# Handing the second block of indexer sums to GpSimd in a hybrid decoder step

## The chip, the cores and the metric

The kernel runs on 1 core of one Trainium2 chip. The metric is the device time of one execution in microseconds (us), from the chip's own clock; of several executions the median is given. Profiles are single executions taken by the hardware profiler. The engines are called by their usual names: PE (TensorE, matrix products), DVE (VectorE), ACT (ScalarE), POOL or GpSimd, and SP, whose queue issues most DMAs.

## The reference

One layer of a decoder is computed for a prompt of 4096 tokens and for 8 decode sequences of 8 new tokens with 1024 past keys each. Three groups of attention heads run side by side: A, a dilated sliding window; B, sparse attention over keys that an indexer selects; C, attention into 256 memory tokens. A common projection comes before and a common output projection behind them.

What matters here is B. For each query the indexer scores every earlier key and keeps the best 256; attention then runs over those alone:

```python
dots  = jnp.einsum('nthd,nsd->ntsh', qi, ki) * IDX_DIM ** -0.5
score = jnp.einsum('ntsh,nth->nts', jax.nn.relu(dots), wi) * IDX_HEADS ** -0.5
score = jnp.where(admissible[None], score, -jnp.inf)
_, sel = lax.top_k(score, topk)
# ... softmax(q . k[sel]) v[sel]
```

There are 8 indexer heads of width 64. A query's score of a key is thus a sum of eight terms, each a weight of the query and head (`wi`) times the relu of a product. All data are f32.

## The kernel before

The program is a row of stages on the one core: the projections, window and memory attention (A and C) of the prompt, sparse attention of the prompt (`attend_sparse`), all attention of the decode sequences (`attend_sampled`), and the output projection. The change is in the two named stages.

`attend_sparse` works on 32 tiles of 128 queries. A tile t has 128(t+1) keys, cut into chunks of 512 (`n_chunks`); two chunks are a block of 1024, called `big` in the code (the last block may be narrower). Three tiles are in work at a time:

- tile t is attended. For each of 6 heads n and each chunk g (a slot), PE makes 512 scores in one of four PSUM banks `SC`, and DVE adds the mask (`bias`), takes the minimum and frees the bank (`biased`, line 1123). ACT makes the exponentials (line 1041), PE turns them (line 1000), ACT copies them out of PSUM (line 1049), and PE multiplies them with the values (line 1010).
- tile t+1 is searched for its 256 best keys: DVE counts eight times how many scores lie above a threshold (line 1190, one pass over all keys of the tile), and between the counts moves the threshold by a chain of operations on a few columns of `col` (lines 1193 to 1215). A mask, a top-8, a replacement and the new bias end the search (lines 1220 to 1234), and `finish` signals `picked`. These are the 14 parts of `part`.
- tile t+2 is indexed. An item is one head h and one chunk c: PE multiplies (line 983) into one of the same four `SC` banks, ACT writes the relu into one of three buffers `relu` of 1024 columns (line 1058). When a block of a head is whole, DVE does `X = relu * iw + X` (`add_index`, line 1156; for head 0 the constant `ties` takes the place of X, line 1153). This is called a sum below.

The order is written out by hand. All four engines walk the same loop over slots (n, g), and `index_share` and `parts_here` lay the items of tile t+2 and the parts of the search of tile t+1 evenly over the slots of tile t. Each engine runs its instructions strictly in that order, and semaphores do the rest: `s_ready` (PE made a bank), `relu_done`, `idx_added` (DVE made a sum), `s_biased`. PE may be four banks ahead of whoever empties them, and ACT's relu number j waits until sum j-3 has freed its buffer. GpSimd only clears a tile in this stage. SP loads the queries of later tiles, stores results, and copies pages for the decode stage.

`attend_sampled` starts by loading, for each of the 8 sequences, the indexer keys (`ikn`, line 1461) and later the memory keys and values (`ck`, `cv`, lines 1467 and 1468); PE waits for each sequence on a semaphore of its own (`i_in[n]`, `c_in[n]`).

Of the kernel before, what the change touches and what calls it, by code (L numbers as in the profile page):

```python
# [27 lines left out]
ALU = mybir.AluOpType  # L28
# [3 lines left out]
P = 128  # L32
# [715 lines left out]
def attend_sparse(nc, ins, outs, scr):  # L748
# [62 lines left out]
    for t in range(NT):  # L811
        first_item.append(first_item[-1] + (8 * n_chunks(t) if t >= 2 else 0))
        first_sum.append(first_sum[-1] + (8 * ((n_chunks(t) + 1) // 2) if t >= 2 else 0))

# [14 lines left out]
    with ExitStack() as ctx:  # L829
# [3 lines left out]
        def sem(name):  # L833
# [38 lines left out]
        s_ready, relu_done, idx_added, s_biased, max_ready = (  # L872
            sem(n) for n in ("s_ready", "relu_done", "idx_added", "s_biased", "max_ready"))
# [5 lines left out]
        @block.gpsimd  # L879
        def _(pool):  # L880
            pool.memset(bq[:, :, :, :], 0.0).then_inc(cleared, 1)

        @block.sync
        def _(sp):
# [55 lines left out]
            for t in range(NT):  # L940
                if t + 4 < NT:
                    sp.wait_ge(s_ready, ring["I", t + 2, 8 * n_chunks(t + 2) - 1] + 1)
                    sp.wait_ge(idx_added, first_sum[t + 3])
                    index_queries(t + 4)
                if t + 2 < NT:
                    sp.wait_ge(s_ready, ring["B", HEADS * t + 5, n_chunks(t) - 1] + 1)
                    queries(t + 2)
                if t:
                    store(t - 1)
                if 4 <= t < 4 + NSEQ:  # L950
                    sp.wait_ge(const_in, 128)
                    sort_pages(t - 4)
# [80 lines left out]
        def _(act):  # L1033
# [17 lines left out]
            def relus(t, k):  # L1051
                h, big, c = index_items(t)[k]
                w, r = width(t, c), ring["I", t, k]
                j = first_sum[t] + 8 * big + h
                if j >= 3:
                    act.wait_ge(idx_added, j - 2)
                act.wait_ge(s_ready, r + 1)
                act.activation(relu[:, j % 3, 512 * (c % 2):512 * (c % 2) + w], SC[r % 4][:, 0:w], ACT.Relu, scale=0.5)\  # L1058
                    .then_inc(relu_done, 1)

            def statistic(t, i):
                L = P * (t + 1)
                if i == 0:
                    act.wait_ge(idx_added, first_sum[t + 1])
# [40 lines left out]
        def _(dve):  # L1105
# [36 lines left out]
            def add_index(t, k):  # L1142
                h, big, cc = index_items(t)[k]
                if cc != min(2 * big + 1, n_chunks(t) - 1):
                    return
                a, b = 1024 * big, min(1024 * (big + 1), P * (t + 1))
                j = first_sum[t] + 8 * big + h
# [4 lines left out]
                if h == 0:  # L1152
                    dve.scalar_tensor_tensor(x, r, w, ties[:, a:b], ALU.mult, ALU.add).then_inc(idx_added, 1)
                else:
                    dve.wait_ge(idx_added, j)
                    dve.scalar_tensor_tensor(x, r, w, x, ALU.mult, ALU.add).then_inc(idx_added, 1)  # L1156
# [172 lines left out]
def attend_sampled(nc, ins, outs, scr):  # L1329
# [51 lines left out]
    with ExitStack() as ctx:  # L1381
# [34 lines left out]
        i_in = [sem(f"i_in{n}") for n in range(NSEQ)]  # L1416
        c_in = [sem(f"c_in{n}") for n in range(NSEQ)]
# [19 lines left out]
        def _(sp):  # L1437
# [22 lines left out]
            for n in range(NSEQ):  # L1460
                sp.dma_start(ikn[:, n, :, :], by_partition(scr["page_i"], n, PAGES)).then_inc(i_in[n], 16)
# [4 lines left out]
            for n in range(NSEQ):  # L1466
                sp.dma_start(ck[:, n, :, :], by_partition(ins["cache_mem_k"], n, 2)).then_inc(c_in[n], 16)
                sp.dma_start(cv[:, n, :, :], by_partition(ins["cache_mem_v"], n, 2)).then_inc(c_in[n], 16)
# [20 lines left out]
        def _(pe):  # L1489
# [14 lines left out]
            def turn_index(n):  # L1504
                pe.wait_ge(i_in[n], 16)
# [672 lines left out]
```

## Time and profile before

| | us |
|---|---|
| median of 3 executions | 6894.01 (6893.06 to 6899.02) |
| profiled execution, its own time | 6855.58 |
| its span, first to last instruction | 6853.8 |
| PE busy (share of the span) | 6011.2 (88%) |
| DVE busy | 3647.1 (53%) |
| ACT busy | 2846.6 (42%) |
| POOL busy | 91.9 (1%) |
| granted PE clock, mean over the span | 0.947 |

Busy times are sums over all stages. The stage of the change lies from about 2603 to 6014 us, and its rows differ much from the mean. An engine's wait in the profile is the idle time just before an instruction, put down to what ended last before it; idle time of an engine that is not the bottleneck costs nothing. The granted clock is a share of the full 2.4 GHz; 0.50 is the lower level of 1.2 GHz.

### The profile page before, as it was taken

Reading aid. Unit: us, or ns where it says so; the run is one execution under the profiler, and the core shown is the slowest. Engines: PE = TensorE matmul, PEld = TensorE weight load, DVE = VectorE, ACT = ScalarE, POOL = GpSimd, SP = SyncE. Lnnn points to the kernel's source line nnn. Section 1 sums busy time; section 2 is a strip of 40 time slices with the busy share of each in tenths; the row PEclk is TensorE's granted clock in tenths of the full one; section 3 lists DMA queues with packets and bytes.
Section 4 is the critical chain, followed back from the end, with each engine's and each line's share of the span. In section 5 each row is a group of like instructions: output and inputs, shape, how many; then the busy total and the mean of one; then the engine's idle time right before and its main releaser. Section 6 shows DMA issues by size and latency. Waiting matters only on the chain. (4 is left out here: it accounts for less than half of the span.)

```text
span 6853.8 us, 78452 instructions
## 1 busy us (share of the span) xinstructions
PE 6011.2 (88%) x25717; PEld 3541.6 (52%) x25717; DVE 3647.1 (53%) x9535; ACT 2846.6 (42%) x6063; POOL 91.9 (1%) x172
## 2 busy tenths in 40 slices
PE   5999999999899985778888888888888888987998
PEld 2444444444666763445555555555555555643444
DVE  1111111111555556888877877777777767353554
ACT  1222222221444553455555555555555555421332
POOL 0000000000000010000000000000000000000000
PEclk8999999999999997899999999999999999888999
DMA  3111111111500003110000000000000000032443
GB/s 125 43 53 43 53 43 53 43 53 43 139 30 27 33 28 88 37 36 27 19 12 12 6 12 6 6 6 6 6 6 6 6 3 4 2 128 90 154 153 124
DMA packets 215242, 301.89 MB, mean 44 GB/s; under 512 B 38114, under 2 KB 169890, under 8 KB 213730
## 3 DMA queue, kind: packets, MB, share of 16 engines
q1 hardware_dynamic: 202514, 256.85, 11.7%
q0 software_dynamic: 12368, 40.71, 1.6%
q8 instruction: 168, 2.75, 0.2%
q14 instruction: 192, 1.57, 0.1%
HBM read 189.98 MB, written 120.08 MB: 45 GB/s over the span
## 5 line engine op out<-in xcount | busy, mean ns | idle before, releaser
L453 PE MATMUL t_zp<-t_w,t_xT 128*128 128x512 f32 (+1 forms) x3696 | 1442.6, 551 | 42.5 <-DVE t_w L406 42.5
L983 PE MATMUL p_SC<-p_ikT,p_iq 128*128 128x512 f32 (+3 forms) x2272 | 1117.6, 598 | 214.1 <-DVE p_mc L1123 213.8
L1010 PEld LDWEIGHTS p_OP<-p_bv,p_PT 128*128 128x128 f32 x6336 | 876.7, 202 | 587.1 <-ACT p_PT L1049 284.3
L1058 ACT ACTIVATE p_relu<-p_SC 128x512 f32<-128x512 f32 (+3 forms) x1136 | 633.7, 565 | 1074.6 <-PE p_SC L983 940.4
L453 PEld LDWEIGHTS t_zp<-t_w,t_xT 128*128 128x128 f32 x3696 | 662.2, 192 | 778.1 <-issue 735.2
L1010 PE MATMUL p_OP<-p_bv,p_PT 128*128 128x64 f32 x6336 | 871.5, 281 | 148.0 <-ACT p_PT L1049 147.9
L974 PE MATMUL p_SC<-p_bkT,p_bq 128*128 128x512 f32 (+3 forms) x1728 | 884.5, 595 | 34.4 <-DVE p_mc L1123 34.1
L983 PEld LDWEIGHTS p_SC<-p_ikT,p_iq 128*128 128x128 f32 x2272 | 439.8, 202 | 779.5 <-issue 423.3
L1123 DVE CUSTOM_DVE_ANT_0 p_S<-p_SC,p_bias 128x512 f32<-128x512 f32 (+3 forms) x864 | 554.4, 645 | 401.9 <-PE p_SC L974 328.9
L1156 DVE SCALAR_TENSOR_TENSOR p_X<-p_relu,p_iw,p_X 128x1024 f32<-128x1024 f32 (+7 forms) x546 | 608.5, 1114 | 220.5 <-ACT p_relu L1058 213.5
L288 ACT ACTIVATE t_z<-t_zp,t_rstd 128x512 f32<-128x512 f32 (+1 forms) x231 | 146.7, 635 | 1309.6 <-PE t_zp L453 1309.6
L1049 ACT ACTIVATE p_PT<-p_TP 128x512 f32<-128x512 f32 (+3 forms) x864 | 481.3, 557 | 445.2 <-PE p_TP L1000 444.1
L1000 PE MATMUL p_TP<-p_ident,p_S 128*128 128x128 f32 x3168 | 531.3, 290 | 104.3 <-ACT p_S L1041 103.9
L1190 DVE TENSOR_SCALAR_CACHE_REDUCE p_Y<-p_X,p_col 128x384 bf16<-128x384 f32 (+29 forms) x240 | 609.6, 2540 | 1.0 <-issue 0.3
L710 ACT ACTIVATE w_S<-w_S,w_o 128x256 f32<-128x256 f32 (+1 forms) x704 | 338.8, 482 | 416.8 <-DVE w_o L676 416.8
L1041 ACT ACTIVATE p_S<-p_S,p_negm 128x1024 f32<-128x1024 f32 (+7 forms) x480 | 476.2, 992 | 14.9 <-DVE p_mjunk L1129 14.9
L2054 PE MATMUL f_zp<-f_w,f_mixT 128*128 128x512 f32 x1056 | 472.0, 606 | 0.0
L1000 PEld LDWEIGHTS p_TP<-p_ident,p_S 128*128 128x128 f32 x3168 | 404.8, 163 | 126.6 <-ACT p_S L1041 122.3
L685 DVE COPY w_PT<-w_TP 128x512 f32<-128x512 f32 (+1 forms) x352 | 226.7, 644 | 263.3 <-PE w_TP L620 263.1
L638 PEld LDWEIGHTS w_OP<-w_v,w_PT 128*128 128x128 f32 x2052 | 250.6, 191 | 158.6 <-DVE w_PT L685 158.6
L2054 PEld LDWEIGHTS f_zp<-f_w,f_mixT 128*128 128x128 f32 x1056 | 203.8, 196 | 245.8 <-issue 245.8
L386 DVE COPY t_qT<-t_tp 128x512 f32<-128x512 f32 (+1 forms) x132 | 81.4, 654 | 447.7 <-PE t_tp L439 446.6
(250 smaller groups left out, 5307.3 us busy)
## 6 DMA issues: line engine op xcount, KB each, us to landing
scr_qkT<-t_qT SPq DMA_DIRECT2D x33, 960.0 KB, 3.7
scr_part<-w_o POOLq DMA_DIRECT2D x96, 198.0 KB, 2.2
f_part<-scr_part SPq DMA_DIRECT2D x32, 594.0 KB, 4.8
t_x<-in_x_prompt SPq DMA_DIRECT2D x32, 512.0 KB, 3.6
f_gate<-scr_gate SPq DMA_DIRECT2D x32, 512.0 KB, 7.6
f_x<-in_x_prompt SPq DMA_DIRECT2D x32, 512.0 KB, 3.3
out_y_p<-f_y POOLq DMA_DIRECT2D x32, 512.0 KB, 6.5
p_iq<-scr_qkT SPq DMA_DIRECT2D x120, 128.0 KB, 2.9
```

The source lines that it names most:

```text
L453: mm = pe.matmul(zp[(NZ * p + c) % 2][:, 0:n], xT[:, p, k, :], w[:, k, a:a + n], start=(k == 0), stop=(k == KD - 1))
L974: pe.matmul(bank(ring["B", n, g])[:, 0:w], bq[:, t % 2, n % HEADS, :], bkT[:, 512 * g:512 * g + w], start=True, stop=True).then_inc(s_read ...
L983: pe.matmul(bank(ring["I", t, k])[:, 0:w], iq[:, t % 2, h, :], ikT[:, 512 * c:512 * c + w], start=True, stop=True).then_inc(s_ready, 1)
L1000: mm = pe.transpose(TP[m % 2][:, b, :], S[:, n % 3, c0:c0 + P], ident[:, :])
L1010: mm = pe.matmul(OP[n % 2][:, 0:HD], PT[:, m % 2, b, :], bv[:, 4 * g + b, s * HD:(s + 1) * HD], start=(g == 0 and b == 0), stop=(last and ...
L1041: act.activation(S[:, n % 3, a:b], S[:, n % 3, a:b], ACT.Exp, scale=-1.0, bias=negm[:, p:p + 1], accum_out=lparts[:, p, big:big + 1]).then ...
L1049: act.activation(PT[:, m % 2, 0:nb, :], TP[m % 2][:, 0:nb, :], ACT.Copy).then_inc(pT_ready, 1)
L1058: act.activation(relu[:, j % 3, 512 * (c % 2):512 * (c % 2) + w], SC[r % 4][:, 0:w], ACT.Relu, scale=0.5)\
L1123: dve.tensor_tensor_reduce(S[:, n % 3, cols], SC[r % 4][:, 0:w], bias[:, cols], -SCALE, -FAR, ALU.add, ALU.min, mc[:, p, g:g + 1]).then_in ...
L1156: dve.scalar_tensor_tensor(x, r, w, x, ALU.mult, ALU.add).then_inc(idx_added, 1)
L1190: link(dve.tensor_scalar(G[:, 0:L], X[:, t % 2, 0:L], c(W + 1), None, ALU.is_gt, ALU.add, accum_out=c(CNT)))
L2054: mm = pe.matmul(zp[2 * p + i][:, :], mixT[:, p, k * P:(k + 1) * P], w[:, k, i * 512:(i + 1) * 512], start=(k == 0), stop=(k == KD - 1))
```

## The change

The sums of the second block (`big == 1`, keys 1024 to 2047) of every indexed tile move from DVE to GpSimd, where each takes two instructions: the relu is multiplied by the weight in place, and then added to X. Items are put in another order, so that the first and second block of one head follow each other, and the third and fourth likewise (before, a whole block of all heads came before the next block). DVE and GpSimd count their sums on semaphores of their own (`idx_added`, `pool_added`), and whoever waited for sums waits for one or both. In the decode stage the eight semaphores for indexer keys and the eight for memory keys become two each, so that PE waits for the loads of four sequences at once.

```diff
@@ attend_sparse
+    def index_sums(t):
+        n = (n_chunks(t) + 1) // 2
+        return [(h, big) for two in range(0, n, 2) for h in range(8) for big in range(two, min(two + 2, n))]
+
     def index_items(t):
-        return [(h, big, c) for big in range((n_chunks(t) + 1) // 2) for h in range(8)
-                for c in range(2 * big, min(2 * big + 2, n_chunks(t)))]
+        return [(h, big, c) for h, big in index_sums(t) for c in range(2 * big, min(2 * big + 2, n_chunks(t)))]
...
+        for h, big in index_sums(t) if t >= 2 else ():
+            who = "pool" if big == 1 else "dve"
+            sum_users.append((who, 1 + sum(w == who for w, _ in sum_users)))
...
@@ gpsimd
+            for t in range(2, NT):
+                for k, (h, big, cc) in enumerate(index_items(t)):
+                    if big != 1 or cc != min(2 * big + 1, n_chunks(t) - 1):
+                        continue
+                    a, b = 1024 * big, min(1024 * (big + 1), P * (t + 1))
+                    j = sum_index(t, h, big)
+                    x, r = X[:, t % 2, a:b], relu[:, j % 3, 0:b - a]
+                    if h == 0:
+                        pool.wait_ge(iq_in[t % 2], 80 * (t // 2))
+                        pool.wait_ge(picked, t - 3)
+                    pool.wait_ge(relu_done, first_item[t] + k + 1)
+                    pool.tensor_scalar(r, r, iw[:, t % 2, h:h + 1], None, ALU.mult).then_inc(pool_added, 1)
+                    pool.wait_ge(pool_added, 2 * sum_users[j][1] - 1)
+                    pool.tensor_tensor(x, r, x if h else ties[:, a:b], ALU.add).then_inc(pool_added, 1)
@@ sync: before index_queries(t + 4)
-                    sp.wait_ge(idx_added, first_sum[t + 3])
+                    sp.wait_ge(idx_added, first_own["dve"][t + 3])
+                    if first_own["pool"][t + 3]:
+                        sp.wait_ge(pool_added, 2 * first_own["pool"][t + 3])
@@ scalar: relus (and likewise statistic, part 0)
-                    act.wait_ge(idx_added, j - 2)
+                    who, count = sum_users[j - 3]
+                    if who == "pool":
+                        act.wait_ge(pool_added, 2 * count)
+                    else:
+                        act.wait_ge(idx_added, count)
@@ vector: add_index
-                if cc != min(2 * big + 1, n_chunks(t) - 1):
+                if big == 1 or cc != min(2 * big + 1, n_chunks(t) - 1):
                     return
@@ attend_sampled
-        i_in = [sem(f"i_in{n}") for n in range(NSEQ)]
-        c_in = [sem(f"c_in{n}") for n in range(NSEQ)]
+        i_in = [sem(f"i_in{half}") for half in range(2)]
+        c_in = [sem(f"c_in{half}") for half in range(2)]
...
-                pe.wait_ge(i_in[n], 16)
+                pe.wait_ge(i_in[n // 4], 16 * 4)
...
-                    pe.wait_ge(c_in[n], 32)
+                    pe.wait_ge(c_in[n // 4], 32 * 4)
```

How the instructions stand on the engines, at three places. The first is DVE, in the slots in which tile 16 is searched (the pass over 128x2176) and tile 17 is indexed, from behind the start of the search to the first count. `p_S` rows are `biased`, `p_X` rows are sums. Before:

```order
L1123 ISA p_S,p_mc<-p_SC,p_bias 128x512
L1123 ISA p_mc 128x1
L1156 SCALAR_TENSOR_TENSOR p_X<-p_relu,p_iw,p_X 128x1024
L1123 ISA p_S,p_mc<-p_SC,p_bias 128x512
L1123 ISA p_mc 128x1
L1129 TENSOR_SCALAR p_mjunk,p_negm<-p_mc 128x4
L1156 SCALAR_TENSOR_TENSOR p_X<-p_relu,p_iw,p_X 128x1024
L1190 TENSOR_SCALAR p_Y,p_col<-p_X,p_col 128x2176
```

And of the changed kernel (line 1123 has become 1161, 1156 is 1194, 1190 is 1228):

```order
L1161 ISA p_S,p_mc<-p_SC,p_bias 128x512
L1161 ISA p_mc 128x1
L1161 ISA p_S,p_mc<-p_SC,p_bias 128x512
L1161 ISA p_mc 128x1
L1167 TENSOR_SCALAR p_mjunk,p_negm<-p_mc 128x4
L1194 SCALAR_TENSOR_TENSOR p_X<-p_relu,p_iw,p_X 128x1024
L1228 TENSOR_SCALAR p_Y,p_col<-p_X,p_col 128x2176
```

Of the two sums ahead of the first count one is gone, the other stands where it stood. The second place is DVE a little later, ahead of the second count of the same search. Before:

```order
L1123 ISA p_S,p_mc<-p_SC,p_bias 128x512
L1123 ISA p_mc 128x1
L1135 TENSOR_SCALAR p_ljunk,p_lsum<-p_lparts 128x2
L1140 RECIPROCAL p_linv<-p_lsum 128x1
L1156 SCALAR_TENSOR_TENSOR p_X<-p_relu,p_iw,p_X 128x1024
L1190 TENSOR_SCALAR p_Y,p_col<-p_X,p_col 128x2176
```

And of the changed kernel:

```order
L1161 ISA p_S,p_mc<-p_SC,p_bias 128x512
L1161 ISA p_mc 128x1
L1173 TENSOR_SCALAR p_ljunk,p_lsum<-p_lparts 128x2
L1178 RECIPROCAL p_linv<-p_lsum 128x1
L1228 TENSOR_SCALAR p_Y,p_col<-p_X,p_col 128x2176
```

The sum between the two counts is gone; it has moved to GpSimd. The third place is GpSimd in the same stage. Before, these rows are its clearing of `bq` and, right behind it, the first rows of the decode stage:

```order
L881 MEMSET p_bq 128x1536
L829 UNCONDITIONAL_BRANCH
L1428 UNCONDITIONAL_BRANCH
L1431 MEMSET d_qa 128x384
L1431 MEMSET d_qb 128x384
```

And of the changed kernel, at the start of tile 17, with the semaphores that each row waits for:

```order
L909 TENSOR_SCALAR p_relu<-p_relu,p_iw 128x1024 [waits p_relu_done,p_picked,p_iq_in1]
L911 TENSOR_TENSOR p_X<-p_relu,p_ties 128x1024 [waits p_pool_added]
L909 TENSOR_SCALAR p_relu<-p_relu,p_iw 128x1024 [waits p_relu_done]
L911 TENSOR_TENSOR p_X<-p_relu,p_X 128x1024 [waits p_pool_added]
L909 TENSOR_SCALAR p_relu<-p_relu,p_iw 128x1024 [waits p_relu_done]
L911 TENSOR_TENSOR p_X<-p_relu,p_X 128x1024 [waits p_pool_added]
```

GpSimd holds 192 such pairs in all, eight for each of the tiles 8 to 31: 136 pairs of 1024 columns (tiles 15 to 31), and eight each of 128, 256, and so on to 896 columns (tiles 8 to 14). Nothing else stands between them on that engine.

## Rows read from the trace of the kernel before

**Rows 1.** Busy time by engine, granted clock and DMA, while tiles 8 to 31 are indexed:
```profile
core 0: us, PE busy (x) PEld busy (x) DVE busy (x) ACT busy (x) POOL busy (x), PEclk, DMA share, GB/s
2906.00:5711.00 2805.00, 2432.93 (x11268) 1539.31 (x11267) 2145.96 (x4833) 1566.13 (x2827) 0.00 (x0) 0.95 0.04 11
```
**Rows 2.** Waits of PE in 2906:5711: us in total, times, longest us:
```profile
PE p_SC L983 <- DVE p_mc L1123: 174.3, 114, 3.7
PE p_OP L1010 <- ACT p_PT L1049: 107.5, 64, 5.3
PE p_TP L1000 <- ACT p_S L1041: 64.4, 67, 3.3
PE p_SC L974 <- DVE p_mc L1123: 24.8, 25, 2.0
```
**Rows 3.** Timeline, 3540:3572: start us, us, engine, line, tiles, idle before and releaser:
```profile
3546.04 1.28 DVE L1156 SCALAR_TENSOR_TENSOR p_X<-p_relu,p_iw,p_X 128x1024 f32<-128x1024 f32 x1 [0.17 <-ACT p_relu L1058]
...
3550.23 0.16 DVE L1203 TENSOR_TENSOR p_col<-p_col 128x4 f32<-128x4 f32 x1
...
3551.86 1.28 DVE L1156 SCALAR_TENSOR_TENSOR p_X<-p_relu,p_iw,p_X 128x1024 f32<-128x1024 f32 x1
...
3553.06 2.47 DVE L1190 TENSOR_SCALAR_CACHE_REDUCE p_Y<-p_X,p_col 128x2176 bf16<-128x2176 f32 x1
...
3558.55 0.69 DVE L1123 CUSTOM_DVE_ANT_0 p_S<-p_SC,p_bias 128x512 f32<-128x512 f32 x1
...
3559.30 2.08 PE L983 MATMUL p_SC<-p_ikT,p_iq 128*128 128x512 f32 x2 [3.38 <-DVE p_mc L1123]
```
**Rows 4.** Busy time and granted clock by 5 us, around that wait (columns as rows 1):
```profile
3550.00:3555.00 5.00, 4.47 (x22) 2.44 (x21) 4.76 (x12) 4.44 (x7) 0.00 (x0) 1.00 0.00 0
3555.00:3560.00 5.00, 1.62 (x4) 0.59 (x3) 4.48 (x20) 0.60 (x1) 0.00 (x0) 0.91 0.00 0
3560.00:3565.00 5.00, 5.00 (x15) 3.25 (x14) 4.72 (x13) 2.22 (x4) 0.00 (x0) 0.50 0.00 0
```
**Rows 5.** DVE's sums by shape in 2906:5711: busy us, mean ns | idle before, releasers:
```profile
L1156 DVE SCALAR_TENSOR_TENSOR p_X<-p_relu,p_iw,p_X 128x1024 f32<-128x1024 f32 x350 | 449.2, 1283 | 174.1 <-ACT p_relu L1058 172.2 <-issue 0.7
...
L1156 DVE SCALAR_TENSOR_TENSOR p_X<-p_relu,p_iw,p_X 128x896 f32<-128x896 f32 x21 | 24.2, 1150 | 8.1 <-ACT p_relu L1058 8.0
...
L1156 DVE SCALAR_TENSOR_TENSOR p_X<-p_relu,p_iw,p_X 128x128 f32<-128x128 f32 x16 | 5.6, 350 | 0.7
```
**Rows 6.** GpSimd's widest instruction anywhere in the trace:
```profile
L1433 POOL MEMSET d_vnew<- 128x2048 f32 x1 | 1.8, 1802 | 0.0
```
**Rows 7.** Timeline, DVE: the last step of two searches, tiles 16 and 17:
```profile
3630.57 1.28 DVE L1234 TENSOR_SCALAR p_bias<-p_Y 128x2176 bf16<-128x2176 f32 x1
...
3736.97 1.35 DVE L1234 TENSOR_SCALAR p_bias<-p_Y 128x2304 bf16<-128x2304 f32 x1
```
**Rows 8.** Waits of ACT in 2906:5711:
```profile
ACT p_relu L1058 <- DVE p_X L1156: 113.3, 58, 4.2
...
ACT p_relu L1058 <- DVE p_X L1153: 17.4, 10, 3.4
```
**Rows 9.** Timeline, ACT at the end of tile 15's indexing: its last relu, its first statistic:
```profile
3433.42 0.60 ACT L1058 ACTIVATE p_relu<-p_SC 128x512 f32<-128x512 f32 x1 [0.26 <-PE p_SC L983]
...
3438.22 1.91 ACT L1067 ACTIVATE p_Y<-p_X 128x2048 bf16<-128x2048 f32 x1 [1.33 <-DVEq L1307]
```
**Rows 10.** Timeline, 5985:6040, the start of decode:
```profile
6022.71 3.67 SPq L1461 DMA_DIRECT2D d_ikn<-scr_page_i  x8
...
6025.60 3.79 PE L1509 MATMUL d_TR<-d_ident,d_ikn 128*64 128x128 f32 x16 [11.55 <-DMA d_ikn<-scr_page_i]
...
6038.27 0.43 SPq L1468 DMA_DIRECT2D d_cv<-in_cache_mem_v  x1
```
**Rows 11.** Time to landing of the loads of `d_ikn`:
```profile
DMA to landing us min/median/max: 2.7/4.6/5.6
```
**Rows 12.** Timeline of PE, 6035:6110: the first use of the memory keys:
```profile
6065.73 1.09 PE L1537 MATMUL d_TR<-d_ident,d_ck 128*128 128x128 f32 x8
```

More of the change, by code:

```diff
@@ L813, in attend_sparse, with sum_index @@
         first_sum.append(first_sum[-1] + (8 * ((n_chunks(t) + 1) // 2) if t >= 2 else 0))
+    sum_users, first_own = [], {"dve": [0], "pool": [0]}
+    for t in range(NT):
+        for h, big in index_sums(t) if t >= 2 else ():
+            who = "pool" if big == 1 else "dve"
+            sum_users.append((who, 1 + sum(w == who for w, _ in sum_users)))
+        for who in first_own:
+            first_own[who].append(sum(w == who for w, _ in sum_users))
+    def sum_index(t, h, big):
+        return first_sum[t] + index_sums(t).index((h, big))
     ring, ring_users = {}, []
@@ L871, in attend_sparse @@
         stored = [sem(f"stored{p}") for p in range(2)]
-        s_ready, relu_done, idx_added, s_biased, max_ready = (
-            sem(n) for n in ("s_ready", "relu_done", "idx_added", "s_biased", "max_ready"))
+        s_ready, relu_done, idx_added, pool_added, s_biased, max_ready = (
+            sem(n) for n in ("s_ready", "relu_done", "idx_added", "pool_added", "s_biased", "max_ready"))
         exp_done, l_summed, inv_ready, p_turned, pT_ready, pv_done, o_out = (
@@ L881, in _ @@
             pool.memset(bq[:, :, :, :], 0.0).then_inc(cleared, 1)
+            pool.wait_ge(const_in, 128)
+            for t in range(2, NT):
[12 more added lines that the diff above has]
+                    pool.tensor_tensor(x, r, x if h else ties[:, a:b], ALU.add).then_inc(pool_added, 1)
         @block.sync
@@ L1063, in statistic @@
                 if i == 0:
-                    act.wait_ge(idx_added, first_sum[t + 1])
+                    act.wait_ge(idx_added, first_own["dve"][t + 1])
+                    if first_own["pool"][t + 1]:
+                        act.wait_ge(pool_added, 2 * first_own["pool"][t + 1])
                     if t > 2:
@@ L1154, in add_index @@
                 else:
-                    dve.wait_ge(idx_added, j)
+                    dve.wait_ge(idx_added, sum_users[j][1] - 1)
                     dve.scalar_tensor_tensor(x, r, w, x, ALU.mult, ALU.add).then_inc(idx_added, 1)
@@ L1460, in _ @@
             for n in range(NSEQ):
-                sp.dma_start(ikn[:, n, :, :], by_partition(scr["page_i"], n, PAGES)).then_inc(i_in[n], 16)
+                sp.dma_start(ikn[:, n, :, :], by_partition(scr["page_i"], n, PAGES)).then_inc(i_in[n // 4], 16)
             sp.dma_start(q[:, :, :], new_slots(slice(0, P), T_AQ, T_AK)).then_inc(small_in, 16)
@@ L1466, in _ @@
             for n in range(NSEQ):
-                sp.dma_start(ck[:, n, :, :], by_partition(ins["cache_mem_k"], n, 2)).then_inc(c_in[n], 16)
-                sp.dma_start(cv[:, n, :, :], by_partition(ins["cache_mem_v"], n, 2)).then_inc(c_in[n], 16)
+                sp.dma_start(ck[:, n, :, :], by_partition(ins["cache_mem_k"], n, 2)).then_inc(c_in[n // 4], 16)
+                sp.dma_start(cv[:, n, :, :], by_partition(ins["cache_mem_v"], n, 2)).then_inc(c_in[n // 4], 16)
             sp.wait_ge(zeroed, 5)
```

4 lines of the change are left out of this document (2 added, 2 removed).

## The prediction, made before the changed kernel was run

> **What bounds the kernel now.** I first read the busy time and granted clock of the stretch in which tiles 8 to 31 are indexed, the only ones with a second block [rows 1]: in 2805 us PE is busy 2433, DVE 2146, ACT 1566, GpSimd not at all, and PE's granted clock is 0.95. PE is nearest to full, so the next view is what PE waits for [rows 2]: 199.1 us for DVE to empty a score bank (174.3 + 24.8, in 139 waits, 1.43 us on average), and 171.9 us for ACT (107.5 + 64.4). DVE, though less busy in sum, sets PE's pace in bursts. The timeline shows one [rows 3]: DVE has a sum at 3546.04, a count, its chain, another sum at 3551.86, a second count from 3553.06, a chain until the next `biased` at 3558.55, and PE stood for 3.38 us until that was done. The chains are short operations like the one at 3550.23. The same place by 5 us [rows 4]: PE busy 1.62 of 5 us, DVE 4.48, and in the next 5 us the granted clock is 0.50, the level of 1.2 GHz. So a burst costs twice, as the wait and as slow work behind it. The clock was at 1.00 while PE was busy 4.47 of 5 us just before.
>
> **What leaves DVE.** 136 sums of 1024 columns at 1.283 us are 174.5 us; 56 narrower ones, from 128 to 896 columns, at the mean of the two ends, (0.350 + 1.150)/2 = 0.750 us, are 42.0 us [rows 5]. Together 216.5 us, a tenth of DVE's busy time in the stretch, and at full width 8 x 1.283 = 10.3 us a tile. They leave where the bursts are: of the two sums in the burst, the order shows that the one at 3546.04 stays and the one at 3551.86 goes, which occupied DVE 1.20 us (to 3553.06). That alone takes the wait of 3.38 us to 2.18. Waits of 1.43 us on average would lose about half, since a sum taken out of every other place makes them shorter by up to 1.2 us and backlogs reach over more than one count. I take 199.1 / 2 = 100 us. It cannot be over 199.
>
> ACT waits 113.3 + 17.4 = 130.7 us for DVE's sums to free a relu buffer [rows 8]. Half of those buffers will be freed by GpSimd, so 65 us go; ACT is mostly not what PE waits for, and I count a quarter, 15 us, as PE's.
>
> The clock: 0.05 of 2805 us is 140 us of PE's work lost [rows 1]. DVE makes 199.1 of PE's 371.0 us of waits, 54%; with half of them gone, 27% of the loss comes back, 38 us.
>
> Without any cost on the other side this is 100 + 15 + 38 = 153 us, 0.7 us of the end for each of the 216.5 us taken from DVE.
>
> **What GpSimd needs.** No row shows it multiplying or adding. The nearest is a clearing of 2048 columns in 1.802 us [rows 6], 0.90 us for 1024 columns that are only written. Below, both instructions of a sum run at that rate, 1.8 us; above, every operand passes one after the other, two for the product and three for the addition, 5 x 0.90 = 4.5 us. I take 0.9 for the product and 1.8 for the addition, whose two inputs I let follow each other, and 0.3 us for the two semaphores: 3.0 us. By the Trainium skill (GPSIMD Engine Reference, section 3.1, Elementwise — side-by-side cycle accounting) an addition of 2048 f32 takes GpSimd 4497 ns; an estimate from that page for 1024 is 2.25 us, and a sum would then take some 3.5 us. No run here shows it yet, and the time forecast would stay.
>
> It has room for either end. From one search's end to the next it is 106.4 us (3736.97 - 3630.57) [rows 7]; tile 17 has five chunks, 40 items, in them 2.66 us each, and one GpSimd sum falls on four items, 10.6 us. ACT's relu number j waits for sum j-3, which lies five items, over 13 us, behind its own last relu. So ACT's new wait on `pool_added`, behind which copies for PE and exponentials are queued, costs nothing up to 4.5 us; it would begin to bite at about 10. At the end of tiles 8 to 15 the last sum is now GpSimd's, and ACT's statistic waits for it: the last relu of tile 15 ended at 3434.02, the statistic began at 3438.22, having waited for the search before [rows 9]. That wait of 4.2 us covers 3.0; at 4.5 it is short by 0.3 us in each of eight tiles. SP's added wait stands in front of loads for two tiles later, a hundred us ahead. Nothing else is queued on GpSimd in this stage. Costed at nothing.
>
> **What DVE and GpSimd do to each other.** No row shows them working side by side. Below, nothing is given back (less than nothing is excluded: GpSimd's work makes no DVE instruction shorter). Above, every GpSimd instruction stops DVE for its whole length. I take a middle: a DVE operation that reads two tiles in SBUF (sums, and most of the chains) waits for a GpSimd instruction that is running. GpSimd is then busy 8 x 3.0 = 24 us of the 85 us (32 of 40 items) in which it has work, 28%. DVE starts 8 sums and about 6 chains there: 14 x 0.28 x half of a mean instruction of 1.35 us is 2.7 us. In a chain of about 2 us a second GpSimd instruction starts with a chance of 16/85 x 2 = 0.38, and holds it for 1.35 us: six chains, 3.1 us. That returns 5.8 of the 10.3 us a tile, 56%, and 44% of 153 us is left: 67 us.
>
> The Trainium skill (SBUF — State Buffer, Who interferes with whom) has a rule against the change: a VectorE instruction with two SBUF inputs and a GpSimd instruction that reads SBUF share a read port, and the one that comes second waits for the first to finish altogether. The trace before cannot show it. With it the price is the one just worked out or the third rival's; without it, the first rival's.
>
> **Decode.** The eight loads of indexer keys are issued from 6022.71 over 3.67 us, 0.46 us apart; PE began at 6025.60, with the first one landed [rows 10]. Now it needs the fourth, issued at 6024.1 and landing a median 4.6 us later [rows 11], at 6028.7: 3.1 us lost (1.2 with the shortest landing, 4.1 with the longest). Nothing hides it, as PE had been waiting for this. The second four and the memory keys come free: the last memory load is issued at 6038.27 [rows 10], and PE's first use of them is at 6065.73 [rows 12].
>
> **The sum.** -67 + 3 = -64 us. The profiled execution took 6855.6 us, so its like would take about 6792; that execution is 38 us below the median of the runs, 6894, and I carry the difference over: 6894 - 64 = **6830 us**. My forecast's own range is 6782 to 6882, for a return of 25% to 90% of the gain.
>
> **Rivals.**
> First, the two engines do not hinder each other. For it: nothing in these rows says that they must. The time is 6894 - 153 + 3 = 6744.
> Second, the change moves the work but not the end: the hindrance returns just about what was gained, or PE's waits turn to ACT (171.9 us already [rows 2]). Then 3 us of decode are left: 6897.
> Third, slower: DVE's queue is the place, and the price is GpSimd's hold on it. From 0.64 us per GpSimd instruction on (10.3 us over 16 a tile) DVE loses more than the sums took. If each of them stops DVE for 0.8 us, more than half its length, a tile costs 12.8 instead of 10.3 us, 2.5 us more; over 216.5/10.3 = 21 full tiles 53 us of DVE, times 0.7 is 37 us, and with decode 6894 + 40 = 6934. For it: DVE is busy 90% of the bursts [rows 4], so an instruction that it waits for is nearly always felt, and a chain has many short operations that can each be caught. Against it: the counts and `biased` read one tile in SBUF, so by this mechanism they are not held, and they are most of DVE's time.
>
> **How the numbers follow.** Forecast 0.45, first rival 0.17, second 0.14, third 0.24. A measurement of this kernel can tell 0.2%, 14 us, from no change. Nearly all of the forecast and the first rival lie below that: faster 0.60; the second, with the forecast's weak end, same 0.15; slower 0.25. The range reaches to the first rival's time, and beyond the third's, whose price has no firm upper end: 6745 to 6945.
>
> **What would show it.** 192 products and 192 additions on GpSimd at 0.9 to 2.7 us each; 432 sums left on DVE. If the forecast holds, PE's waits for `p_mc` in the stretch fall from 199 to about 150, the granted clock rises by about 0.01, and DVE's own sums and chain operations take longer than 1.283 and 0.16 us here and there. The first rival: those durations do not move at all, and the waits fall to 100. The third: sums and chains on DVE grow by more than 10 us a tile, and PE waits longer for `p_mc` than before. What would make all of it wrong is a GpSimd sum of 10 us or more: then ACT waits on `pool_added`, and the relu ring sets the pace. In decode PE should begin 3 us later after the first load.

## The result, and the profile after

| | before | after |
|---|---|---|
| median of 4 executions, us | 6895.66 (6893.06 to 6899.02) | 6990.84 (6948.17 to 6994.53) |
| ratio, 95% interval | | 1.0124 (1.009 to 1.0157) |
| profiled execution, us | 6855.58 | 6989.72 |

The changed kernel is 95 us slower. The forecast was 6830 us and the range ended at 6945.

Executions of both kernels fall on two levels some 40 us apart, and the two profiled ones lie on different levels, which makes a part of the difference between the two profiles. Where this part comes from shows at the start of the decode stage. The columns are those of [rows 1]; the first fence is of the kernel after, the second of the kernel before:

```profile
2907.00:5804.00 2897.00, 2464.70 (x11260) 1559.62 (x11259) 2177.70 (x4645) 1565.06 (x2824) 868.00 (x370) 0.93 0.04 11
...
6150.00:6200.00 50.00, 49.04 (x102) 18.44 (x102) 9.33 (x21) 6.22 (x15) 0.00 (x0) 0.50 0.21 83
```
```profile
6055.00:6105.00 50.00, 35.84 (x148) 15.79 (x146) 37.98 (x118) 8.80 (x31) 0.00 (x0) 0.90 0.27 104
```

Some 30 us after PE's start in decode it is at the granted clock 0.50 in the one, with 49.04 of 50 us busy, and at 0.90 in the other. Of the 134 us between the two profiles some 37 are this and 3.6 the decode's later start (**Decode** below). The rest, some 93 us, is in the sparse stage: the row of after that answers to [rows 1] has 2897 us for the same tiles, against 2805. The cast that reads the verdict of a search, once a tile, shows the same from end to end (count, shortest, median and longest in ns, first and last start). Before, then after:

```profile
L1296 DVE CAST p_undone<-p_SC x30: 145/146/147, 2654.5 to 5851.1; 1x1 int32<-1x1 f32 x30
```
```profile
L1334 DVE CAST p_undone<-p_SC x30: 145/145/147, 2657.8 to 5944.9; 1x1 int32<-1x1 f32 x30
```

The last start moved by 93.8 us. Below, the stage's end means this start. It scatters from one execution to the next: e1 below leaves the sparse stage as it was, and in its profile the stage ends 7.4 us later than in that of the kernel before. A difference of a few us between two profiles says nothing.

In the first row of after DVE is busy 2177.70 us, 32 more than in [rows 1], although 216.5 us of sums have left it, and the clock fell from 0.95 to 0.93. PE's waits for DVE to empty a score bank (`p_mc`) did not fall but rose, from 199.1 us [rows 2] to 246.9 (223.7 + 23.2):

```profile
PE p_SC L1015 <- DVE p_mc L1161: 223.7, 114, 6.4
PE p_OP L1042 <- ACT p_PT L1081: 121.5, 68, 6.7
PE p_TP L1032 <- ACT p_S L1073: 63.2, 67, 3.3
PE p_SC L1006 <- DVE p_mc L1161: 23.2, 25, 1.8
```

GpSimd's two instructions at full width, by form (busy us, mean ns of one):

```profile
L909 POOL TENSOR_SCALAR p_relu<-p_relu,p_iw 128x1024 f32<-128x1024 f32 x136 | 389.2, 2862 | 1637.0 <-ACT p_relu L1094 1637.0
L911 POOL TENSOR_TENSOR p_X<-p_relu,p_X 128x1024 f32<-128x1024 f32 x119 | 280.8, 2360 | 9.9
```

A sum takes 2.86 + 2.36 = 5.2 us there, against the 3.0 taken and the upper bound of 4.5. What DVE's own instructions do under it shows by line, before and then after: the smaller-of-two of the chain, its first operation behind the count, its test for a sign, and for comparison the count.

```profile
L1190 DVE TENSOR_SCALAR_CACHE_REDUCE p_Y<-p_X,p_col 128x1152 bf16<-128x1152 f32 (+22 forms) x184 | 528.6, 2873 | 0.0
...
L1202 DVE TENSOR_SCALAR p_col<-p_col 128x2 f32<-128x2 f32 x161 | 27.0, 168 | 4.7
L1206 DVE TENSOR_TENSOR p_col<-p_col 128x4 f32<-128x4 f32 x161 | 26.4, 164 | 5.5
L1198 DVE SCALAR_TENSOR_TENSOR p_col<-p_col,p_signs 128x2 f32<-128x2 f32 x161 | 26.3, 163 | 5.6
```
```profile
L1228 DVE TENSOR_SCALAR_CACHE_REDUCE p_Y<-p_X,p_col 128x1152 bf16<-128x1152 f32 (+22 forms) x184 | 528.7, 2873 | 0.0
...
L1244 DVE TENSOR_TENSOR p_col<-p_col 128x4 f32<-128x4 f32 x161 | 85.8, 533 | 5.5
L1236 DVE SCALAR_TENSOR_TENSOR p_col<-p_col,p_signs 128x2 f32<-128x2 f32 x161 | 57.0, 354 | 5.6
L1240 DVE TENSOR_SCALAR p_col<-p_col 128x2 f32<-128x2 f32 x161 | 49.7, 309 | 4.7
```

The counts, which read one tile, have moved by 0.1 us in 528. The smaller-of-two on four columns takes three times as long (533 ns against 164). The timeline of after shows one being held (start, us):

```profile
3415.82 2.85 POOL L909 TENSOR_SCALAR p_relu<-p_relu,p_iw 128x1024 f32<-128x1024 f32 x1 [4.79 <-ACT p_relu L1094]
...
3417.87 0.16 DVE L1236 SCALAR_TENSOR_TENSOR p_col<-p_col,p_signs 128x2 f32<-128x2 f32 x1
3418.07 0.62 DVE L1240 TENSOR_SCALAR p_col<-p_col 128x2 f32<-128x2 f32 x1
3418.72 0.16 DVE L1241 TENSOR_TENSOR p_col<-p_col 128x4 f32<-128x4 f32 x1
3418.75 2.37 POOL L911 TENSOR_TENSOR p_X<-p_relu,p_X 128x1024 f32<-128x1024 f32 x1
3418.92 2.22 DVE L1244 TENSOR_TENSOR p_col<-p_col 128x4 f32<-128x4 f32 x1
3421.17 0.16 DVE L1250 TENSOR_TENSOR p_col<-p_col 128x2 f32<-128x2 f32 x1
...
3422.07 0.69 DVE L1161 CUSTOM_DVE_ANT_0 p_S<-p_SC,p_bias 128x512 f32<-128x512 f32 x1
...
3422.83 1.13 PE L1006 MATMUL p_SC<-p_bkT,p_bq 128*128 128x512 f32 x2 [0.96 <-DVE p_mc L1161]
```

GpSimd's product runs from 3415.82 to 3418.67. An operation with two operands passes under it in its usual 0.16 us; the `tensor_scalar` behind it ends at 3418.69, with the product. Then the addition runs to 3421.12, and the two-operand operation that began inside it ends at 3421.14, after 2.22 us instead of 0.16. The next `biased` is late by that, and PE waits for it.

To have one number for this, I add up from the timeline, over all DVE instructions of the stage, what each lasted beyond the usual length of its line and shape, where that is over 0.1 us. I call it the held time. It is 0 in the kernel before and **236.2 us** in the kernel after (195 instructions); with another choice of the usual length the sums here and below come out up to 5% apart. Of the 236.2 us, 199 fell to 115 instructions running beside an addition. 97 of these ended within 0.03 us of the addition. The other 18 are wide ones (sums, and the mask laid on X), and ended 0.15 to 1.09 us behind it, a good part of their own length: a sum of 1.28 us ended 1.08 us behind. By kind of DVE instruction, some 176 us fell to small operations with two operands, 38 to small `tensor_scalar` operations and copies, which have one, and 21 to the wide ones.

### The profile page after: what moved, and what is told of

It is laid out like the page before. It is cut to its first block and busy times, and to the rows that moved or that the text cites. A ratio compares the mean times of both kernels' runs of the same rounds, so it can differ in the third digit from the quotient of the medians.

```text
span 6987.9 us, 78503 instructions
## 1 busy us (share of the span) xinstructions
PE 6082.9 (87%) x25717; PEld 3575.1 (51%) x25717; DVE 3677.2 (53%) x9343; ACT 2846.0 (41%) x6063; POOL 970.2 (14%) x556
## 5 line engine op out<-in xcount | busy, mean ns | idle before, releaser
L1015 PE MATMUL p_SC<-p_ikT,p_iq 128*128 128x512 f32 (+3 forms) x2272 | 1134.6, 606 | 266.6 <-DVE p_mc L1161 266.4
L909 POOL TENSOR_SCALAR p_relu<-p_relu,p_iw 128x1024 f32<-128x1024 f32 (+7 forms) x192 | 484.6, 2524 | 2254.9 <-ACT p_relu L1094 2254.9
L1194 DVE SCALAR_TENSOR_TENSOR p_X<-p_relu,p_iw,p_X 128x1024 f32<-128x1024 f32 (+7 forms) x378 | 431.4, 1141 | 142.9 <-ACT p_relu L1094 139.6
L911 POOL TENSOR_TENSOR p_X<-p_relu,p_X 128x1024 f32<-128x1024 f32 (+7 forms) x168 | 344.2, 2049 | 14.0
```

The lines of the kernel that those rows point to most:

```text
L909: pool.tensor_scalar(r, r, iw[:, t % 2, h:h + 1], None, ALU.mult).then_inc(pool_added, 1)
L1015: pe.matmul(bank(ring["I", t, k])[:, 0:w], iq[:, t % 2, h, :], ikT[:, 512 * c:512 * c + w], start=True, stop=True).then_inc(s_ready, 1)
```

## The experiments

Theory: GpSimd's instructions hold DVE's until they end. Rivals: the new order and the late sums make ACT and the loads wait; the loss is in the decode's semaphores; or whatever keeps GpSimd busy costs the same.

**e1, decode alone.** The kernel before, with `i_in[n]` and `c_in[n]` replaced by `i_in[n // 4]` and `c_in[n // 4]`.

> The kernel before with the decode loads' semaphores alone (one for each half of the sequences instead of one for each sequence). If the loss of the change sat in the decode's wait for four sequences, this kernel would be some 90 us above the kernel before. By the trace of after (6.47 us from the first load's issue to PE's first transpose, 2.89 before) it is 3.6 us slower, that is within 0.1% of the kernel before: same.

6896.91 us, ratio 0.9984 (0.9965 to 1.0003): no change that can be measured. The decode is not where the loss is.

**e2, order alone.** The kernel after with all sums done by DVE and none by GpSimd; two more conditions on `big` follow from the line shown:

```diff
-            who = "pool" if big == 1 else "dve"
+            who = "dve"
```

> The kernel after with all sums given back to VectorE: the new order of the sums (head by head over two blocks), the new counts of the semaphores and the decode's semaphores stay, GpSimd does nothing. Theory (GpSimd's two instructions hold VectorE's): the loss is gone, 6890 to 6910 us, the kernel before and 4 us for the decode. Rival (the new order makes ScalarE's ring of score banks and the statistics wait): the loss stays, 6960 us or more.

6905.50 us, ratio 1.0015 (0.9991 to 1.0038), no held time, PE's larger wait for `p_mc` as before:

```profile
PE p_SC L1015 <- DVE p_mc L1161: 173.1, 115, 4.8
```

So order, semaphores and decode together cost nothing that can be measured. The loss comes with GpSimd's instructions.

**e3 and e4, shrunk and write-only, first form.** GpSimd's instructions became one-column memsets (e3) or six whole memsets (e4), and the second block's scores stayed zero.

> The kernel after with every wait and signal of it, but GpSimd's product and addition shrunk to a memset of one column of the relu buffer (for head 0 a memset of the block of the index scores to zero instead of the addition); the sums of the second block of keys are left out. VectorE is freed of the 216.5 us of these sums, and GpSimd is busy next to nothing. Theory (GpSimd's busy time holds VectorE): VectorE's chain operations are back at their durations of before (the smaller-of-two at 0.2 us) and the sparse stage is 153 us shorter than before: 6730 to 6770 us. Rival (the loss is in the waits: ScalarE's relus, the statistics and the loads that wait for GpSimd): those waits stay in part, at least half of the loss too, 6900 us or more.

> The kernel after with GpSimd as long busy per sum (five memsets of the relu buffer, one behind the other, and one of the block of index scores, 0.9 us each by the 1802 ns of 2048 columns: 5.4 us against 5.2 us), but reading nothing; the sums of the second block of keys are left out. Theory one (GpSimd's reading instructions hold VectorE's operations with two operands in the on-chip memory): VectorE is free, the chain operations are as before, and only GpSimd's latency stays, 6740 to 6830 us. Theory two (any GpSimd instruction holds VectorE as long as it runs): as after, 6930 to 6990 us. Rival (late sums, whatever GpSimd does in the time): as after too, but with the chain operations as short as before.

Both missed for a reason of their own, 9591.81 and 9655.26 us: the long search of the code's other branch ran in 24 tiles (its scan alone, 24 times, took 135 us in e3). I take it that with 1024 equal scores the eight counts do not reach their target; this was argued. The two tell nothing of the theories.

**e5 to e8, the two instructions taken apart.** Now head 7 keeps its two instructions, its addition reading the first block's scores (for whose last sum it waits), so that the numbers to be searched are ordinary. The kernel leaves out the second block's sums of heads 0 to 6, whose instructions become:

```diff
-  pool.tensor_scalar(r, r, iw[:, t % 2, h:h + 1], None, ALU.mult)
-  pool.tensor_tensor(x, r, x if h else ties[:, a:b], ALU.add)
+  e5: pool.memset(r[:, 0:1], 0.0)        pool.memset(r[:, 0:1], 0.0)
+  e6: 5 x pool.memset(r, 0.0), chained   pool.memset(x, 0.0)
+  e7: the product as it was              pool.memset(r[:, 0:1], 0.0)
+  e8: pool.memset(r[:, 0:1], 0.0)        pool.tensor_tensor(x, r, ties[:, a:b], ALU.add)
```

> The kernel after with every wait and signal of it. For heads 0 to 6 GpSimd's product and addition are shrunk to a memset of one column of the relu buffer; head 7 keeps both, its addition putting the scores of the first block and its own product into the second block, so that the search for the threshold has ordinary numbers. The second block's sums of heads 0 to 6 are left out. GpSimd's work falls to an eighth. Theory (GpSimd's busy time holds VectorE): 7 of 8 parts of the 248 us that VectorE lost come back and with them the gain that the first rival of the prediction named, 153 us of the sparse stage less than before: 6740 to 6800 us, PE's waits for the maximum fall to about 100 us. Rival (the waits of ScalarE, of the statistics and of the loads for GpSimd's late sums, or the order): at least half of the loss stays, 6870 us or more.

> As the last, but for heads 0 to 6 GpSimd is as long busy per sum as in the kernel after (five memsets of the relu buffer, each behind the last, and one of the block of index scores, 0.9 us each by the 1802 ns of 2048 columns: 5.4 us against 5.2 us), reading nothing. The second block's sums of heads 0 to 6 are left out. Theory one (what holds VectorE is that GpSimd reads the on-chip memory): VectorE's chain operations are as before, the time within 40 us of the kernel with the shrunk instructions, 6740 to 6840 us, for late sums alone. Theory two (any GpSimd instruction holds VectorE while it runs): 6930 to 6990 us and the smaller-of-two operations up to a memset's 0.9 us. Rival (late sums and not VectorE): 6930 us or more with chain operations as short as before.

> As the kernel with the shrunk instructions, but the product is whole for all heads (2.85 us each, it reads one block), the addition of heads 0 to 6 a memset of one column. The second block's sums of heads 0 to 6 are left out. If VectorE is held for as long as GpSimd runs, whatever it reads, the product makes 2.85 of 5.2 parts of the loss: between the shrunk kernel and the kernel after at 0.55, about 6880 us. If only an instruction with two operands in the on-chip memory holds VectorE, it makes nothing: within 20 us of the shrunk kernel.

> As the kernel with the shrunk instructions, but the addition is whole for all heads (2.36 us each, two operands: the relu block and the table of ties), the product of heads 0 to 6 a memset of one column. The second block's sums of heads 0 to 6 are left out. If VectorE is held as long as GpSimd runs: 0.45 of the loss, about 6850 us. If only two operands hold it: the whole loss less the product's time, 6930 us or more.

| | us (ratio, interval) | held us | end of the stage against before | larger wait of PE for `p_mc` |
|---|---|---|---|---|
| before | | 0 | 0 | 174.3 |
| e5 shrunk | 6815.13 (0.9891, 0.9852 to 0.993) | 24.3 | -80.8 | 121.9 |
| e7 product | 6853.30 (0.9935, 0.9919 to 0.995) | 66.3 | -43.6 | 148.7 |
| e6 memsets | 6852.05 (0.9927, 0.9903 to 0.9951) | 83.4 | -39.6 | 148.5 |
| e8 addition | 6917.55 (1.0039, 1.002 to 1.0058) | 123.5 | +22.0 | 194.9 |
| after | 6990.84 (1.0124, 1.009 to 1.0157) | 236.2 | +93.8 | 223.7 |

The end of the stage follows the held time. From e5 to after it is 174.6 us for 211.9, 0.82 us of the end for each us held. GpSimd was busy 939 us in e6 and 868 in after, and per sum as long, yet e6 is 39.6 us ahead of before. So being busy, or late, is not what costs most: against e5 the memsets cost 41.2 us, with 59.1 us more of held time. The two expectations by GpSimd's time, 0.55 and 0.45 of the loss, both failed: against e5 the product costs 37.2 us and the addition 102.8, though the product is the longer. Nor does only the addition hold: the product made 42.0 us of held time more than e5 (66.3 - 24.3). Which instruction is held, by which, shows in the same three lines of the chain, for e6, e7 and e8 (the lines have moved; the costliest stands first; x168, as these rows reach to the stage's end):

```profile
L1253 DVE TENSOR_SCALAR p_col<-p_col 128x2 f32<-128x2 f32 x168 | 65.5, 390 | 4.9
L1257 DVE TENSOR_TENSOR p_col<-p_col 128x4 f32<-128x4 f32 x168 | 35.8, 213 | 5.7
L1249 DVE SCALAR_TENSOR_TENSOR p_col<-p_col,p_signs 128x2 f32<-128x2 f32 x168 | 31.7, 189 | 5.8
```
```profile
L1244 DVE TENSOR_SCALAR p_col<-p_col 128x2 f32<-128x2 f32 x168 | 43.7, 260 | 4.9
L1248 DVE TENSOR_TENSOR p_col<-p_col 128x4 f32<-128x4 f32 x168 | 40.0, 238 | 5.8
L1240 DVE SCALAR_TENSOR_TENSOR p_col<-p_col,p_signs 128x2 f32<-128x2 f32 x168 | 37.0, 220 | 5.8
```
```profile
L1243 DVE SCALAR_TENSOR_TENSOR p_col<-p_col,p_signs 128x2 f32<-128x2 f32 x168 | 73.0, 435 | 5.8
L1251 DVE TENSOR_TENSOR p_col<-p_col 128x4 f32<-128x4 f32 x168 | 47.3, 281 | 5.7
L1247 DVE TENSOR_SCALAR p_col<-p_col 128x2 f32<-128x2 f32 x168 | 38.9, 231 | 4.9
```

In e5, where only head 7 runs whole, the three lines stand at 29.6 (`tensor_scalar`), 35.8 and 31.7 us. The memsets of e6 leave the two operations with two operands exactly there, and hold the `tensor_scalar`. The addition of e8 holds both kinds, which then last up to 2.37 us. The product of e7 holds the `tensor_scalar`, and of 341 two-operand operations beside it 34.

Which ones the product holds depends on when they begin. Beside e7's products of 1024 columns (2.84 us each), 31 two-operand operations of the chain began in a product's first 1.1 us. Four of them, within 0.08 us of its start, passed; the other 27 all ended 1.12 to 1.16 us after its start. Of the 232 that began later none was held. The `tensor_scalar` operations and copies of the chain go another way: of 37 that began between 1.04 and 1.82 us none was held, and the 45 that began between 1.84 and 2.69 us all ended with the product. The timeline of e7 shows both beside one product:

```profile
3882.56 2.84 POOL L909 TENSOR_SCALAR p_relu<-p_relu,p_iw 128x1024 f32<-128x1024 f32 x1 [13.07 <-ACT p_relu L1098]
...
3882.80 0.90 DVE L1245 TENSOR_TENSOR p_col<-p_col 128x4 f32<-128x4 f32 x1
...
3883.72 0.16 DVE L1248 TENSOR_TENSOR p_col<-p_col 128x4 f32<-128x4 f32 x1
...
3883.92 0.17 DVE L1219 TENSOR_SCALAR p_col<-p_col 128x2 f32<-128x2 f32 x1
...
3884.41 1.02 DVE L1222 TENSOR_SCALAR p_col<-p_col 128x4 f32<-128x4 f32 x1
```

The kernel after has the same pattern: 0 of 247 two-operand operations held that began later than 1.1 us. Why the product works in such stretches no run shows.

The Trainium skill (SBUF — State Buffer, Who interferes with whom) says that a VectorE instruction with two SBUF inputs shares a port pair only with a GpSimd instruction that reads SBUF, and one in a two-port mode with any; whoever starts first keeps it to its end. The traces agree for memset and addition, as far as two-operand operations go. For the product, which reads SBUF, they agree only in part: its hold on two-operand operations ended 1.1 us after its start, not with it at 2.84 us, and between 1.04 and 1.82 us it let the `tensor_scalar` pass. Whether the `tensor_scalar` here is in a two-port mode no run shows.

**e9 and e10, the chain without two SBUF operands.** If the operands are what matters, the hold must go when one of them lies in PSUM, with GpSimd's work left as it is. e9 is the kernel after, whole, with

```diff
-  OP = [... psum_tensor(f"p_OP{i}", [P, 512], F32) for i in range(2)]
+  OP = [... psum_tensor("p_OP", [P, 512], F32)] * 2
+  pcol = ... psum_tensor("p_pcol", [P, 64], F32)
-  if g == 0 and n >= 2: pe.wait_ge(o_out, n - 1)
+  if g == 0 and n >= 1: pe.wait_ge(o_out, n)
   def c(i, n=1):
-      return col[:, i:i + n]
+      return (pcol if i in (CNT, PEN, W2, DS, DS_1, ST, ZF, ZP, ZC, ZC + 4) else col)[:, i:i + n]
-  dve.tensor_tensor(c(DS, 2), col[:, V:V + 4:2], col[:, V + 1:V + 4:2], ALU.add)
+  dve.tensor_reduce(c(DS, 2), c(V, 4).rearrange("q (a s) -> q a s", a=2), AX.X, ALU.add)
```

and e10 the same edit in the kernel before.

> The kernel after, nothing left out, with VectorE's threshold chain taken from its two operands in the on-chip memory SBUF: the columns that one operation hands to the next lie alternately in the matmul accumulators (PSUM) and in SBUF, so that nearly every chain operation has at most one operand in SBUF (the sum of two neighbours becomes a reduction of one operand). The accumulator bank for it is taken from the value product, whose two banks become one, with a wait more for PE. GpSimd's work is that of the kernel after. Theory (GpSimd's addition holds VectorE instructions with two operands in SBUF until it ends): of the 245 us that VectorE lost some 180 come back, the time falls to 6810 to 6870 us, below the kernel before. Rival (GpSimd's instructions hold every VectorE instruction that uses SBUF, or the loss is GpSimd's late sums): 6950 us or more.

> The same placing of the chain's columns and the single bank of the value product put into the kernel before, where GpSimd does nothing in this stage. Both theories: what the placing costs or gives by itself, without contention. The chain's operations are as long as before to within 20 ns, the single bank makes PE wait a few tenths of a us for each of 192 heads: 6895 to 6960 us. If it came out more than 50 us below the kernel before, the gain of the run above would not be the contention's.

e9: 6800.60 us, ratio 0.9857 (0.9841 to 0.9873). e10: 6899.70 us, ratio 1.0007 (0.9989 to 1.0025). The edit gives nothing by itself (in e10's profile the stage even ends 19.3 us later than before), and turns the loss into a gain where GpSimd works. The edit also takes one PSUM bank from the value product, in e9 and e10 alike. The three lines in e9, then its waits:

```profile
L1241 DVE TENSOR_SCALAR p_pcol<-p_col 128x2 f32<-128x2 f32 x168 | 27.4, 163 | 5.0
L1237 DVE SCALAR_TENSOR_TENSOR p_col<-p_pcol,p_signs 128x2 f32<-128x2 f32 x168 | 27.2, 162 | 5.7
L1245 DVE TENSOR_TENSOR p_col<-p_col,p_pcol 128x4 f32<-128x4 f32 x168 | 26.5, 157 | 5.7
```
```profile
PE p_SC L1016 <- DVE p_mc L1162: 137.8, 99, 4.9
```

All three are back at the durations of before, with GpSimd's 5.2 us a sum beside them. The held time is 76.8 us, a third of what it was. The stage ends 56.4 us earlier than in the kernel before, and that is the edit's gain, some 0.8%. The medians are 96.5 us apart; the other 40 are of the size of the step in the decode that is shown under the result, and I do not count them as the edit's. This is the version that beats both kernels.

**e11 and e12, further the same way.** e11 takes four of the operations that were still held from two SBUF operands; e12 gives GpSimd the fourth block as well (`big in (1, 3)`).

> The kernel of e9 with four of the operations that were still held taken from two SBUF operands too (the mean is also written to PSUM, the spread and the deviation lie there, the square takes its second factor as a scalar). In e9's trace these are held for about 45 us in sum. Theory (two operands in SBUF against GpSimd's addition): they are back at their durations of before, and the kernel is 20 to 40 us faster than e9, 6760 to 6785 us. Rival (what is held is a matter of when an operation is issued, not of its operands): the next operations of the chain are held instead, and the time is that of e9, 6795 to 6805 us.

> The kernel of e11, with the sums of the fourth block of keys (tiles 24 to 31, 64 sums of 128 to 1024 keys) given to GpSimd as well. If only the hold on two-operand operations made the change slow, VectorE is relieved of some 45 us more, and 0.5 to 0.7 of it comes off: 6730 to 6770 us. Rival: in these tiles GpSimd's 5.2 us a sum come late for ScalarE's relu buffers, of which there are three, and the gain is eaten: the time of e11 or above.

e11: 6791.50 us, ratio 0.9861 (0.9831 to 0.989). The held time fell by 28.1 us to 48.7 and the stage ends 23.9 us earlier than in e9, as expected, but the median is only 9 us lower and above the expected 6785. How much of the 24 us is lasting is open. e12: 6812.07 us, ratio 0.9873 (0.9839 to 0.9907), where 6730 to 6770 were expected. Its stage ends 0.4 us behind e11's, and the two profiled executions took 6818.15 and 6819.47 us: no gain that shows, although DVE's busy time in 2907 to 5720 fell from 2071.80 to 2025.14 us. Its rival's price shows in part: ACT's first statistic waited 18.9 us in sum for GpSimd, 5.8 in e11. PE's larger wait for `p_mc` was 127.0 us against 131.7, so I take it that DVE's sums in these tiles no longer stood before PE; this was not tested. Moving the sums without the decode's semaphores was not tried.

## Why the prediction was wrong

**What bounds the kernel**: right. Of the 92 us that the same tiles took longer, 47.8 are PE's longer waits for `p_mc` (246.9 against 199.1), 31.8 are PE's own work at the lower clock (2464.70 against 2432.93 us busy, 0.93 against 0.95), and 14.0 its waits for ACT's copies (121.5 against 107.5).

**The gain without hindrance**, 153 us: too large. e5 has 24.3 us of held time and a gain of 80.8; with 0.82 us for each of these the gain without any would be 101 us, 0.47 us for each us of sums instead of 0.7. The waits that were to halve fell by 70 of 199.1 us in e5 (to 121.9 + 7.3). This takes from the size; by itself it does not turn the sign.

**GpSimd's price**: the step that failed first. I took 0.9 + 1.8 + 0.3 = 3.0 us from a memset and closed the bounds at 4.5; the product took 2.86 us, the addition 2.36. The upper bound let every operand pass at the memset's rate, which bounds nothing: a memset of 1024 columns took 0.95 us in e6 and is no operation on operands. The product was what no row and no estimate covered. The estimate from the Trainium skill (GPSIMD Engine Reference, section 3.1, Elementwise — side-by-side cycle accounting) was 2.25 us for the addition, near the measured 2.36.

**What is given back**: the mechanism was right in part. Two-operand operations do wait for a running GpSimd addition, and counts and `biased` do not. But the product holds them in its first 1.1 us only, and `tensor_scalar` operations and copies, which have one operand and were left out, are held too (38 of the 236 us). The size was wrong by the price. Put into the prediction's own formula, 5.2 us a sum make GpSimd busy 41.6 of 85 us, 49%; 14 starts then cost 14 x 0.49 x 1.3 = 8.9 us and six chains 6 x 0.38 x 2.6 = 5.9, together 14.8 us a tile. Measured are 236.2 / 21 = 11.2. Both are over the 10.3 us that were taken away, so nothing of the gain is left. With 3.0 us it came to 5.8. That the formula lies no further off is partly luck: it lets the product hold as the addition does, and leaves the `tensor_scalar` out.

**What a held us costs**: I had 0.7 both ways. Held time cost 0.82, sums taken away gave 0.47. The sum by these is -101 + 0.82 x 236.2 + 3.6 = +96 us, 6990; two points of it (e5, after) made the rate, and the others lie at -44 measured, -47 by the rate (e7), -40 and -33 (e6), +22 and 0 (e8). I read the difference between 0.47 and 0.82 so: what was held is the chain between count and next `biased`, in the burst for which PE waits. That the place makes the rate was argued, not shown.

So the forecast of -64 missed the +96 by 160 us in three steps. The held time, at the forecast's own rate of 0.7, is 165 us where 86 (56% of 153) were given back, 80 us more; the gain without hindrance is 52 us smaller; and the dearer rate, 0.12 x 236.2, is 28 us. The price alone would have ended at about 6910 us, just slower; the other two made most of the loss that was measured.

**No cost on ACT and SP**: right. ACT waited 29.3 + 3.8 us for GpSimd's buffers and 5.4 for its last sums, and for DVE's 45.8 instead of 113.3 [rows 8].

**Decode**, 3.1 us: right. From the first load's issue to PE it is 6.47 us now, 2.89 before [rows 10], 3.6 more:

```profile
6115.99 3.67 SPq L1499 DMA_DIRECT2D d_ikn<-scr_page_i  x8
...
6122.46 2.93 PE L1547 MATMUL d_TR<-d_ident,d_ikn 128*64 128x128 f32 x12 [15.13 <-DMA d_ikn<-scr_page_i]
```

**The 38 us carried over** from the profiled run to the median: right. Some 37 of them are the step at the start of decode; that the median of after has this step like that of before was luck.

**The rivals**: the third came, as named: DVE's queue, GpSimd's hold, PE waiting longer than before. Its hold per GpSimd instruction was 236.2 / 336 = 0.70 us on the full tiles that it counted, where it assumed 0.8 and put the turning point at 0.64. With 0.70 its own sum gives 236.2 - 216.5 = 19.7 us of DVE, 0.7 of that and 3 for the decode, 6911; its 6934 is nearer to the measured time by a hold set too high, and still short by 57, for the 0.7 and for a gain without hindrance that was not there. The first rival falls with the held time, which it has at nothing. The second, 6897, is 94 us short.

## What to carry to other kernels

Before work goes from VectorE to GpSimd, look at what VectorE does beside it. In these traces small operations with two SBUF operands were held to the end of a GpSimd addition (up to 2.37 us instead of 0.16), and small `tensor_scalar` operations and copies by GpSimd's memsets too; counts, `biased`, and chain operations with one of two operands in PSUM were not. If a chain of small operations sits on the path, put every second operand into PSUM first; here the stage then ended 56.4 us ahead of the kernel before instead of 93.8 behind it. A price without a row of the same kind of instruction has no upper bound: work out at which price the sign turns, and forecast from there. And a microsecond taken from an engine need not be worth what a microsecond added to it costs: here it was 0.47 against 0.82.

## What the runs showed of the hardware

- GpSimd's product with a scalar per partition is slower than its addition of two tiles: 2862 against 2360 ns for 128x1024 f32; a memset of that size took 952 ns (e6).
- The hold goes both ways, by who began first. In the kernel after a product that began under a long two-operand operation of DVE took 3.85 us instead of 2.84; DVE's operation ran on for 1.1 us:

```profile
3744.97 2.54 DVE L1258 SCALAR_TENSOR_TENSOR p_Y<-p_Y,p_X 128x2304 f32<-128x2304 bf16 x1
...
3746.37 3.85 POOL L909 TENSOR_SCALAR p_relu<-p_relu,p_iw 128x1024 f32<-128x1024 f32 x1 [7.41 <-ACT p_relu L1094]
```

  DVE's chain operations are short, so this is rare: the mean of the additions of 1024 columns stays at 2360 ns, the shortest being 2338.
- The product of 1024 columns holds small two-operand operations through its first 1.1 us, and small `tensor_scalar` operations in its last 1.0 us (e7); the addition holds both to its end.
- A count whose result goes to PSUM reads its accumulator in 141 ns instead of 83.
- At the start of decode PE's granted clock stayed at 0.50 (1.2 GHz) in the kernel after through a stretch in which PE was busy 49.04 of 50 us, and was at 0.90 in the kernel before. The clock was 0.90 in the profile of e10 too, and 0.50 in those of e1, e2, e5 to e9, e11 and e12, which all have the decode's two semaphores. But e1 alone, with those semaphores, was no slower than the kernel before; no run here shows what decides.
